# Part of three output-projection tiles computed among the first attention scores, in a two-layer mixer on eight cores

### What does this kernel compute?

```python
def mixer_layer(x, mod, ...):
    shift, scale, gate = jnp.split(mod, 3, axis=-1)
    h = rmsnorm(x, g_norm) * (1.0 + scale[:, None]) + shift[:, None]
    u = h @ w_in
    ...
    attn = mla_attention(q_nope, q_rope, k_nope, kr_all, v)   # 4 heads of 128: rows 0 to 3 of the mix
    pool = pool_mix(px, pool_w, pool_s)                       # 256 columns: rows 4 and 5
    conv = cb * short_conv(cc * ch, conv_w)                   # 256 columns: rows 6 and 7
    mixed = jnp.concatenate([jax.nn.silu(g_mla) * attn,
                             jax.nn.silu(g_pool) * pool,
                             jax.nn.silu(g_conv) * conv], axis=-1)
    y = x + gate[:, None] * (mixed @ w_out)
    return y, ckv, kr
```

### What was edited?

For each layer, the products over rows 4 to 7 of the mix of the first three output tiles of the first half are made in a bank of their own (6, 6 and 7) in score units 1, 3 and 6. ScalarE multiplies each by the gate and writes it to an f32 buffer after exponentials 1, 5 and 7. GpSimd adds the buffer to the state. The later `wout` of these three tiles runs over rows 0 to 3 alone, and its `residual` waits for the addition.

```diff
+        early = [pooledT[:, :, :].rearrange("p a b -> p (a b)").bitcast(F32)] + [
+            sb("early1", (128, 512), F32)[:, :]] * 2
...
+            def early_tile(l, oc):
+                b, free = banks.take(("early", l, oc), bank=(6, 6, 7)[oc])
+                for s, v in at("pe", free, ("wout", l, 0)):
+                    e.wait_ge(s, v)
+                for k in range(4, 8):
+                    for s, v in at("pe", ("mix", l, k, 0)):
+                        e.wait_ge(s, v)
+                    ins = e.matmul(psG[b], ring[wout_slot(l, 0)][:, k * 512 + oc * 128:k * 512 + (oc + 1) * 128],
+                                   mixT[:, k, hsl(0)], start=(k == 4), stop=(k == 7))
+                ins.then_inc(sig("pe_out", ("early", l, oc)), 1)
...
             def wout(l, half, oc, n):
-                for k in range(8):
+                ks = range(4) if half == 0 and oc < 3 else range(8)
+                for k in ks:
...
                         ramp_piece(l, i)
+                    if s in (1, 3, 6):
+                        early_tile(l, (1, 3, 6).index(s))
                     if s >= 7 and s % 2 == 1:
                         spread(l, (s - 7) // 2)
...
+                def early_out(oc):
+                    tile = ("early", l, oc)
+                    for s, v in at("act", tile, ("modT", l, 16 + oc), ("pooly", l, 1, 1),
+                                   ("early add", l, 1) if oc == 2 else None, ("early add", l - 1, oc) if l else None):
+                        e.wait_ge(s, v)
+                    e.activation(out=early[oc], in_=psG[banks.of[tile]], func=AF.Identity,
+                                 scale=modT[:, l, 16 + oc:17 + oc]).then_inc(
+                        sig("a_early", ("free", tile), ("early out", l, oc)), 1)
                 for u in range(NU):
                     exps(l, u)
+                    if u in (1, 5, 7):
+                        early_out((1, 5, 7).index(u))
                     if u >= 5 and u % 2 == 1:
                         reciprocals(l, (u - 5) // 2)
...
             def residual(l, half, oc):
-                for s, v in at("dve", name, ("modT", l, 16 + oc)):
+                for s, v in at("dve", name, ("modT", l, 16 + oc),
+                               ("early add", l, oc) if half == 0 and oc < 3 else None):
...
+            def early_add(l, oc):
+                for s, v in at("pool", ("early out", l, oc)):
+                    e.wait_ge(s, v)
+                e.tensor_tensor(out=xT[:, oc, hsl(0)], in0=xT[:, oc, hsl(0)], in1=early[oc],
+                                op=ALU.add).then_inc(sig("p_early", ("early add", l, oc)), 1)
...
                     if u > 2 and u % 2 == 1:
                         split(l, (u - 3) // 2)
+                    if u in (4, 6, 9):
+                        early_add(l, (4, 6, 9).index(u))
                     if u >= 6 and u % 2 == 0:
                         gates(l, (u - 6) // 2)
```

More of the change, by code:

```diff
@@ L674, in wout @@
                     ins = e.matmul(psG[b], slot[:, k * 512 + mm * 128:k * 512 + (mm + 1) * 128], mixT[:, k, hsl(half)],
-                                   start=(k == 0), stop=(k == 7))
+                                   start=(k == 0), stop=(k == ks[-1]))
                 ins.then_inc(sig("pe_out", ("wo", l, oc, half)), 1)
@@ L865, in stage @@
                         name = ("pool", l, jh, c)
-                        for s, v in at("act", name, ("pooly", l, 0, c) if jh else ("pooly", l - 1, 1, c) if l else None):
+                        for s, v in at("act", name, ("pooly", l, 0, c) if jh else ("pooly", l - 1, 1, c) if l else None,
+                                       ("early add", l - 1, 0) if l else None):
                             e.wait_ge(s, v)
```

### What did one profiled run look like?

How to read it: one execution, slowest core, us unless ns; L and a number is a source line. 1 busy time by engine, 2 the same in 40 slices (tenths; PEclk the granted TensorE clock), 3 DMA queues, 4 the chain that set the end, 5 groups by cost and what they waited for, 6 DMA issues and landing times.

```text
span 462.9 us, 9473 instructions; the slowest of 8 cores (458.4 to 462.9 us)
## 1 busy us (share of the span) xinstructions
PE 422.1 (91%) x2996; PEld 222.5 (48%) x2996; DVE 318.4 (69%) x515; ACT 248.3 (54%) x385; POOL 113.9 (25%) x291
## 2 busy tenths in 40 slices
PE   0669989999999899999999999999999899999991
PEld 0224455645454355545545444644443455555580
DVE  2359207958766999995445817558876999994395
ACT  2600048451327888875347867131328889893451
POOL 0730020411614134333402000000504233332000
PEclk9989979999999999999999999999999999999997
DMA  7999999999598899999799985265493999999047
GB/s 222 227 165 172 175 189 155 165 216 162 92 175 141 139 174 216 168 182 185 114 161 143 148 133 88 38 171 77 86 135 59 180 190 188 199 184 156 1 143 223
DMA packets 120497, 71.07 MB, mean 154 GB/s; under 512 B 104576, under 2 KB 108672, under 8 KB 118784
## 3 DMA queue, kind: packets, MB, share of 16 engines
q0 software_dynamic: 11760, 32.36, 45.3%
q1 hardware_dynamic: 108256, 38.05, 42.8%
q10 hardware_dynamic: 432, 0.04, 0.1%
HBM read 69.50 MB, written 6.82 MB: 165 GB/s over the span
## 4 chain that ended last, share of the span: by engine, by line
PE 54%; ACT 14%; DMA 12%; DVE 6%; issue 5%; SPq 4%; POOL 2%; ACTq 0%; DVEq 0%; POOLq 0%
PE psS L490 18%; ACT work L886 10%; DMA ring<-w_in 9%; PE psS L674 9%; PE psO L490 4%; SPq L1614 4%; PE psS L570 3%; ACT hT L886 3%; DVE work L1221 3%; DMA xT_s<-xT 2%; PE psO L661 2%; PE psS L536 2%; PE psS L346 2%; PE psS L562 2%; PE psS L522 2%
## 5 line engine op out<-in xcount | busy, mean ns | idle before, releaser
L1221 DVE CUSTOM_DVE_ANT_1 work<-psS,maskb_s 128x1536 f32<-128x1536 f32 x64 | 110.7, 1756 | 7.7 <-PE psS L614 5.6
L490 PE MATMUL psS<-hT,ring 128*128 128x512 bf16 x440 | 104.4, 385 | 1.1 <-ACT hT L806 0.7
L886 ACT ACTIVATE work<-work,lowest 128x1536 bf16<-128x1536 f32 x52 | 81.9, 1574 | 13.6 <-DVE lowest L1221 10.5
L490 PEld LDWEIGHTS psS<-hT,ring 128*128 128x128 bf16 x440 | 42.5, 99 | 52.6 <-issue 5.6
L614 PE MATMUL psS<-knT,qnT 128*128 128x512 bf16 x192 | 51.9, 380 | 1.4 <-DVE lowest L1221 1.4
L628 PE MATMUL psS<-krall,qrT 64*128 64x512 bf16 x192 | 36.3, 380 | 6.3 <-DVE lowest L1221 5.6
L674 PE MATMUL psS<-mixT,ring 128*128 128x512 bf16 x184 | 41.3, 379 | 0.0
L1481 POOL TENSOR_TENSOR work<-work,mixT 128x256 f32<-128x256 f32 x32 | 21.5, 670 | 67.0 <-DVE rec L1231 52.1
L661 PE MATMUL psO<-work,hT 128*128 128x256 bf16 x288 | 35.4, 273 | 1.0 <-ACT work L893 1.0
L1400 POOL DMA_DIRECT2D ring<-w_in x11 | 6.2, 564 | 119.7 <-PE psS L410 37.0
L843 ACT ACTIVATE mixT<-psS,bias 128x512 bf16<-128x512 f32 x13 | 8.5, 691 | 49.9 <-DVE bias L982 40.3
(11 more groups left out here) (197 smaller groups left out, 678.8 us busy)
## 6 DMA issues: line engine op xcount, KB each, us to landing
ring<-w_in POOLq DMA_DIRECT2D x9, 1024.0 KB, 16.3
work<-w_mod POOLq DMA_DIRECT2D x27, 256.0 KB, 8.9
xT_s<-xT SPq DMA_DIRECT2D x8, 512.0 KB, 10.1
ring<-w_out POOLq DMA_DIRECT2D x4, 1024.0 KB, 11.3
mslot<-w_mod POOLq DMA_DIRECT2D x13, 256.0 KB, 10.6
ring<-w_in POOLq DMA_DIRECT2D x4, 512.0 KB, 9.6
ckvT_out<-work SPq DMA_DIRECT2D x4, 512.0 KB, 4.9
yT<-xT_s SPq DMA_DIRECT2D x4, 512.0 KB, 3.8
```

The costliest lines, as they stand in the source:

```text
L490: ins = e.matmul(psG[b], slot[:, k * w + off:k * w + off + 128], hT[:, k, hsl(half)], start=(k == 0), stop=(k == 7))
L886: e.activation(out=prob[u % 5], in_=ssb[u % 2], func=AF.Exp, scale=-1.0, bias=lowest[:, u % 4:u % 4 + 1], accum_out=sums[:, u % 4:u % 4 + ...
L1221: e.tensor_tensor_reduce(out=ssb[u % 2].rearrange("p (a b) -> p a b", a=6), in0=psS[u % 2][:, :].rearrange("p (a b) -> p a b", a=6), in1=m ...
```

### How long did it take before?

| what | value |
|---|---|
| median of 3 runs | 465.44 us (463.44 to 527.64) |
| profiled execution, its own time | 464.54 us |
| its span on the slowest core (core 5) | 462.9 us |
| spans of the 8 cores | 458.4 to 462.9 us |
| granted TensorE clock, mean per core | 0.977 to 0.985 |
| busy: TensorE / VectorE / ScalarE / GpSimd | 422.1 / 318.4 / 248.3 / 113.9 us |
| `scores_out` on VectorE (64 units) | 110.7 us, 1,756 ns each |
| `exps` on ScalarE (52 of the 64, the largest group) | 81.9 us, 1,574 ns each |
| output tiles on TensorE, line 674 (184 of the products) | 41.3 us, 379 ns each |
| chain that ended last, by engine | PE 54%, ACT 14%, DMA 12%, DVE 6% |

### Faster or slower?

Run time went up by 1.6%.

The changed kernel takes 471.26 us in the median, the kernel before 464.0 us: the ratio is 1.0162 (95% interval 1.0136 to 1.0188), or 7.5 us more (6.3 to 8.7). The medians are over all executions, whereas every ratio and difference here leaves out the few slow ones (the changed kernel has one of 531.86 us, in which the cores of one die had a granted clock of 0.81 to 0.82). The forecast was 470.0 us, 5.5 us more than the profiled execution of before.

What follows compares the result with a forecast made beforehand. VectorE and ScalarE alternating pace the first score units, TensorE the attention's end. Added 9.8 us minus 3.6 gained is 6.2, less 0.7 absorbed: 464.5 plus 5.5 gives 470.0 us, range 465.5 to 475.0.

Steps and rivals of the forecast that it cites:

- The bank that the second tile waits for: Unit 3, each layer: second early tile waits for ScalarE to free the first's bank; rotary scores start about 2.2 us late.
- The spreads that wait for the evictions: Units 7 and 9: spread waits for eviction, ScalarE's copy for both, scores behind them: 1.2 to 1.5 us each.
- The gain at the end: Dense end of attention: 12 fewer products per layer, partly lost waiting for ScalarE's copy; 2.0 us in layer 1, 3.6 altogether.
- The absorption: Other waits of the attention should absorb some 0.7 us of the net 6.2 us added.
- GpSimd: GpSimd's additions of the early tiles' buffer lie beside the added 9.8 us, with no cost counted for them.
- The strongest other way: Early delays mostly absorbed further on, for instance by waits for transposed probabilities; dense-end gain remains: about 462 us.

### Why was the prediction right, and where its sizes were off?

The prediction forecast 5.5 us more, 470.0 us, and the kernel takes 7.5 us more, 471.26. (The times lie closer than the differences because the forecast started from the profiled execution, 464.5 us, and the median of the kernel before is 464.0 us; that is luck.) The main cause is that the early tiles put waits into a stretch that VectorE and ScalarE pace by turns: the step between two drains of scores (the starts of `scores_out` in two following units of 128 queries, counted from 0) grew by 3.2 us per layer at unit 3, 1.5 at unit 7 and 1.4 at unit 9 (medians over the cores), against 1.7 and 2.1 us that the shorter output tiles gave back at the ends of the two layers. It is the waits and not the work: with the second tile made in unit 4 in place of 3, all else unchanged, the kernel was only 2.0 us slower than the one before (ratio 1.0042, interval 1.0016 to 1.0069), and with the second and third eviction one exponential earlier as well, it was 1.7 us faster (0.9963, 0.994 to 0.9986), with every product, eviction and addition in place. That cannot be told from the 2.1 us (0.9 to 3.3) that the kernel gained with the shorter output tiles alone and none of the early work.

- **The bank that the second tile waits for** (forecast: 2.2 us per layer). The mechanism is as forecast: the second tile needs the bank of the first, TensorE stood idle for 1.15 us until ScalarE had evicted the first tile, and the drain of unit 3 came late. The size was too small: 3.2 us in the median. Where TensorE kept its full clock the step went from 1.8 to 4.2 us, 2.4 us more; on 10 of the 16 stretches of eight cores and two layers, the granted clock fell (0.57 to 0.60 of full speed over the 4 us from the tile's start, that is, down to 1.2 from 2.4 GHz for most of it), and the tile and the scores behind it ran slower, 3.1 to 3.7 us more in all. Before the tile TensorE had been busy for 0.85 of 2 us. So this term was mis-sized mainly because the prediction priced the products after the wait at full clock; 0.2 us of it is missing at full clock too. The Trainium skill, "TensorE: Matmul & The Clock Gate", section "HAM oscillation — how this bites in real kernels", describes how TensorE's waits for data inside a kernel send it back to its lower clock, so that the next burst of products starts slow. The trace agrees in kind, with the 0.57 above, and not in size: the waits in the example of the Trainium skill are for DMA and some 3 to 5 us long, while the one here was for a bank and 1.15 us long, and the clock fell behind it on ten stretches and held on six.
- **The spreads that wait for the evictions** (TensorE's small products that spread the reciprocals take the bank of an early tile; forecast: 1.2 to 1.5 us each at units 7 and 9). Right: 1.55 and 1.34 us in layer 0, 1.49 and 1.38 in layer 1. An eviction itself is 0.67 us; most of the rest is ScalarE's copy waiting for a spread that waits for that eviction (0.68 and 0.63 us on the slowest core in layer 1). The forecast left out one more wait, of the third tile's products for the modulation products ahead of them in bank 7 (0.75 us on that core in layer 1); with both evictions moved, 0.6 us of the cost at unit 7 was left.
- **The gain at the end** (forecast: 1.6 us in layer 0, 2.0 in layer 1). Right in the two ends: 1.70 and 2.06 us in the changed kernel, and the products of pair 13 with the values wait 0.57 us for ScalarE's copy, as forecast. The 12 products per layer would be worth 2.6 us if TensorE were never waiting. With the shorter end alone the whole kernel gained 2.1 us (0.9 to 3.3) rather than 3.6, so that not all of a gain at the ends reaches the time of the slowest core. In that kernel's profile the slowest core had waits for transposes in both stretches of layer 1: from unit 9 to 31 it took 45.98 us, against a median of 43.66, and its end took 46.50 us, against a median of 46.31 before the change, with the same products held up 1.76 us by a transpose.
- **The absorption** (forecast: 0.7 us). The stretch from unit 9 to 31 became 0.61 and 0.15 us shorter in the median. In the kernel before the stretch differed from core to core, in layer 0 from 43.0 to 45.2 us; with the change it is 42.8 to 43.0 on all eight. On the slowest core of before, exponentials (line 886) waited for transposes, as the list of its waits over both layers shows (total us, times, longest):

```profile
ACT work L886 <- DMA work<-work: 1.9, 2, 1.2
ACT work L886 <- DMA wq<-work: 0.9, 1, 0.9
ACT hT L886 <- DMA wq<-hT: 0.8, 1, 0.8
```

  On the slowest core of the changed kernel no exponential waits for a transpose. The likely reading is that transposes are done by the time the delayed exponentials come, so that part of a delay costs nothing on the cores where the transposes were behind; no run tests it by itself. That the medians add up to the forecast 0.7 us is luck in part, as a single core gained up to 2.3 us in layer 0.
- **GpSimd** (forecast: beside the path). Its additions took 1.27 us each, and no operation on the slowest core of the changed kernel waited for them; with all of them in place, the kernel with the moved tile and evictions was faster than before.
- **The strongest other way** (delays mostly absorbed, about 462 us) did not come: with the early part alone the kernel was 9.9 us slower than before, and the ends were as long as before, so absorption is small beside the delays.

So the cost at unit 3, forecast 1.0 us per layer too small, makes the 2.0 us by which the sum fell short; the other terms hold within half a microsecond each.

### What carries over to other kernels?

Work moved into the idle time of one engine can still be paid for by the order in which it asks for buffers: look up who frees the bank it takes, where that engine's eviction stands in its own order, and which instruction behind it waits in turn. Here a shift by one unit of a tile and of two evictions was worth 9.2 us (7.5 slower to 1.7 faster, on two chips). At the other end, the gain of removed products stops where another input of the next operation arrives later: here ScalarE's copy, by 0.57 us, and on one core a transpose, by 1.76 us.

### What was not expected of the hardware?

TensorE's granted clock fell to about half in 10 of 16 stretches after a wait of 1.15 us for a bank in a stretch with little work (0.85 of 2 us busy), and held in the other six, with the same wait and the same busy time ahead of the tile. What decides between the two stays open. Going by the step from drain to drain, the lower clock cost 0.7 to 1.3 us each time (4.9 to 5.5 us in place of 4.2). With the tile made one unit later, without the wait, it held at 1.00 on all cores in both layers.
